# The output projection's weights in slots of 1 MB, each issued when the slot two ahead of it has landed

## The chip, the cores and the metric

One Trainium2 chip. The same program runs on all 8 of its cores, each with its own 32 of the 256 tokens as the rows that it finishes, and with its own copy of all inputs. The metric is the device time of one execution in microseconds, of the slowest core; a kernel's time is the median of several executions.

## The reference, cut to what matters

One residual layer of a hybrid encoder with 2048 channels: RMSNorm, one combined input projection, three branches (latent attention, causal pooling, gated linear attention), each projected back to 2048 channels and merged with sigmoid gates, then the output projection, the residual and a final RMSNorm.

```python
h = rmsnorm(x, norm_g)
proj = h @ w_in                                  # 2048 x 13392
...
ys = jnp.stack([y_a, y_b, y_c], axis=2)
p = jnp.einsum('bsnw,nwd->bsnd', ys, w_branch)   # three times 1024 x 2048
g = jax.nn.sigmoid(gates.reshape(B, S, N_BRANCH, D) + b_merge)
merged = jnp.sum(g * p, axis=2)
return x + merged @ w_out                        # 2048 x 2048, then the final rmsnorm
```

All weights are float32. The output projection's matrix `w_out` is 16 MB.

## The kernel before, in words

Every core reads all the weights once, in the order in which they are used, and nothing is kept for a second use. The weights go through one buffer in SBUF, `ring`, of 22,528 float32 columns on 128 partitions (11.5 MB). The list `STREAM` (line 86) cuts them into 71 slots: 16 of the first part of `w_in` ("a"), 16 of its second part ("g"), those of the small matrices between them, four of 2 MB for each branch's projection, eight of 1 MB ("vc"), and at the end `w_out`.

`ring_places` (line 92) gives each slot its place in the ring, one behind the other and round again, and in `ROOM_AFTER` the number of slots that must have been used before this one may be written: the last of the older ones that it overlaps, or the one 15 places back, since there are 16 landing semaphores (`LANDINGS`).

SyncE issues all the slots from one queue, in the order of `STREAM` (line 328). Before a slot it waits for `slot_used` to reach `ROOM_AFTER`, and for nothing else. TensorE waits for a slot's landing semaphore in `slot` (line 350), multiplies with it, and counts `slot_used` up. A transfer raises its semaphore by 16 in all, and every wait is for the full 16, that is for the whole slot.

`w_out` is cut like this before the change: six slots "out" of 2 MB, which hold two rows of the matrix (16 KB in one piece) on each partition, three slots "row" of 1 MB with one row (8 KB) on each partition, and two halves "last" of 0.5 MB, whose pieces are 1 KB long. Row block kt of the matrix (kt from 0 to 15) is 128 of its rows: 2k and 2k+1 come in slot "out" k, 12 to 14 in the "row" slots, and 15 in "last".

The computation around it: the branches are projected by `project_slot` (line 357), branch 2 last (line 625). VectorE and ScalarE merge and turn the result (`merged_done`, `mergedT_done`), TensorE adds the residual (line 632), and then `out_row` (line 641) multiplies one row block into the two banks of the output: 8 matmuls, which the profile counts as 16. The last block follows in two halves (line 658), each with its sum of squares on ScalarE (line 755), and then come the final norm and two stores of 128 KB.

In slot numbers: branch 2 is 56 to 59, "out" is 60 to 65, "row" 66 to 68, "last" 69 and 70. "out" 0 may be written once 56 slots have been used, "out" 5 once 60 have, "row" 0 once 62 have, and the two halves once 63 have. After the change the "row" slots are 60 to 74 and the halves 75 and 76; "row" 0 needs 55 slots used, "row" 2 needs 56, "row" 14 needs 64.

Of the kernel before, what the change touches and what calls it, by code (L numbers as in the profile page):

```python
# [29 lines left out]
P = 128  # L30
D = 2048
# [3 lines left out]
G4 = P // OWN  # L35
CHUNK = 64
EPS = 1e-6
HEADS, NOPE, ROPE, DV = 8, 128, 64, 128
HALF = ROPE // 2
QW = NOPE + ROPE  # L40
LORA = 512
G_HEADS, G_DK, G_DV, G_RANK, G_TAU = 4, 128, 256, 16, 16.0
WINDOWS = (2, 4, 8, 16)
GROUPS = 4
WIDTH = 1024
NEG = -1e30
KT = D // P
LT = LORA // P
NCOL = 512
# [13 lines left out]
RING = 22528  # L63
LANDINGS = 16
PAGED = ("g", "uq", "pool", "uk", "uv")
PAIRED = ("branch0", "branch1", "branch2", "out")
A_COLS = C_VC
G_COLS = G_RANK + WIDTH + 3 * D
A_KROPE, A_ZA, A_Q, A_K = C_KROPE, C_ZA, C_QC, C_QC + LORA
G_ZC, G_GATES = G_RANK, G_RANK + WIDTH  # L70
SLOTS = {"a": (KT, 1, A_COLS), "g": (KT, 1, G_COLS), "vc": (8, 2, WIDTH), "uq": (4, 1, HEADS * QW),
         "uk": (1, HEADS, LORA), "uv": (2, 2, WIDTH), "pool": (1, 2 * GROUPS, 256), "out": (6, 2, D), "row": (3, 1, D), "last": (2, G4, NCOL // 2)}
for _n in range(3):
    SLOTS[f"branch{_n}"] = (4, 2, D)

# [1 line left out]
def _all(name):  # L77
    return [(name, k) for k in range(SLOTS[name][0])]


def _some(name, first, end):
# [3 lines left out]

STREAM = (_all("a") + _some("g", 0, 3) + _all("uq") + _some("g", 3, 5) + _all("pool") + _all("uk") + _some("g", 5, 10) + _all("uv")
          + _some("g", 10, KT) + _all("branch1") + _some("branch0", 0, 2) + _all("vc") + _some("branch0", 2, 4)
          + [s for name in ("branch2", "out", "row", "last") for s in _all(name)])
AT = {slot: n for n, slot in enumerate(STREAM)}


def ring_places():
# [82 lines left out]
def trunk_kernel(nc, x, positions, consts, mask, rows, spread, gains, gate_w, small_w, w_in, mla_w_uq, mla_w_ukT, mla_w_uv,  # L175
# [4 lines left out]
        "vc": w_in_d[:, :, C_VC:C_VC + WIDTH],  # L180
        "uq": mla_w_uq.rearrange("(t p) n -> p t n", p=P),
        "uk": mla_w_ukT, "uv": mla_w_uv.rearrange("(t p) n -> p t n", p=P),
        "pool": pool_w.rearrange("g (t p) n -> p (g t) n", p=P), "out": w_out.rearrange("(k p t) n -> p k (t n)", p=P, t=2),
        "row": w_out[D - 4 * P:D, :].rearrange("(k p t) n -> p k t n", k=2, t=2),
        "last": w_out[D - 2 * P:D, :].rearrange("(p t) (j h n) -> p t h j n", t=2, j=G4, h=2)[:, 1],
    }
    for n in range(3):
# [2 lines left out]
    with ExitStack() as ctx:  # L190
# [81 lines left out]
        slot_landed = [sem(f"slot_landed{k}") for k in range(LANDINGS)]  # L272
        x_landed = [sem(f"x_landed{k}") for k in range(TB)]
        slot_used, const_landed, rows_landed = (sem("slot_used"), sem("const_landed"), sem("rows_landed"))
# [49 lines left out]
        @block.sync  # L324
        def _(sp):
            for tb in range(TB):
                sp.dma_start(x_tok[:, tb, :], x[tb * P:(tb + 1) * P, :]).then_inc(x_landed[tb], 16)
            for s, (name, k) in enumerate(STREAM):
                n, kts, cols = SLOTS[name]
                if ROOM_AFTER[s]:  # L330
                    sp.wait_ge(slot_used, ROOM_AFTER[s])
                dst, src = ring[:, PLACE[s]:PLACE[s] + kts * cols], source[name]
                if name == "row":
                    sp.dma_start(dst, src[:, k // 2, k % 2]).then_inc(slot_landed[s % LANDINGS], 16)
                elif name == "last":
                    sp.dma_start(dst.rearrange("p (t n) -> p t n", t=kts), src[:, k]).then_inc(slot_landed[s % LANDINGS], 16)
                elif name in PAIRED:
                    sp.dma_start(dst, src[:, k]).then_inc(slot_landed[s % LANDINGS], 16)
                else:
                    sp.dma_start(dst.rearrange("p (t n) -> p t n", t=kts), src[:, k * kts:(k + 1) * kts]).then_inc(slot_landed[s % LANDINGS], 16)  # L340
            sp.wait_ge(y_done, 1)
            sp.dma_start(out[:, 0:256], y_out[:, 0:256]).then_inc(stored, 16)
            sp.wait_ge(stored, 32)
# [3 lines left out]
        def _(pe):  # L347
            mm = nc.tensor.matmul

            def slot(name, k):  # L350

                n, kts, cols = SLOTS[name]
                s = AT[name, k]
                pe.wait_ge(slot_landed[s % LANDINGS], 16 * (s // LANDINGS + 1))
                return ring[:, PLACE[s]:PLACE[s] + kts * cols].rearrange("p (t n) -> p t n", t=kts)
# [20 lines left out]
            for tb in range(TB):  # L376
                pe.wait_ge(x_landed[tb], 16)
                pe.wait_ge(diag_done, tb + 1)
                for q in range(4):
                    for n in range(4):  # L380
                        kt = 4 * q + n
                        last = mm(bank[TURN_BANKS[tb][q]][:, n * P:(n + 1) * P], x_tok[:, tb, kt * P:(kt + 1) * P], rstd_diag[:, tb, :], start=True, stop=True)  # L382
# [4 lines left out]
            for q in range(4):  # L387
                pe.wait_ge(hT_done, q + 1)
                for n in range(4):
                    kt = 4 * q + n  # L390
                    last = mm(bank[TURN_BANKS[0][q]][:, n * P:(n + 1) * P], x_tok[:, 1, kt * P:(kt + 1) * P], band_norm, start=True, stop=True)  # L391
# [13 lines left out]
            for kt in range(KT):  # L405
                first, end = kt == 0, kt == KT - 1
                w = slot("a", kt)[:, 0]
# [17 lines left out]
                for h in range(G_HEADS):  # L425
                    last = mm(bank[K_BANKS[h // 2]][:, h % 2 * SEQ:(h % 2 + 1) * SEQ], w[:, A_K + h * G_DK:A_K + (h + 1) * G_DK], hT[:, kt, :],  # L426
                              start=first and h % 2 == 0, stop=end and h % 2 == 1)
# [37 lines left out]
            for n in range(2):  # L465
                for m in range(2):
                    for tb in range(TB):
                        last = nc.tensor.transpose(bank[n][:, (TB * m + tb) * P:(TB * m + tb + 1) * P],
                                                   c_tok[:, tb, (2 * n + m) * P:(2 * n + m + 1) * P], ident)
# [9 lines left out]
            for tb in range(TB):  # L479
                last = mm(bank[0][0:ROPE, tb * P:(tb + 1) * P], k_rope[:, tb].rearrange("p s f -> p (s f)"), ident, start=True, stop=True)  # L480
# [3 lines left out]
            for n in range(2):  # L484
                last = nc.tensor.transpose(bank[2][:, n * P:(n + 1) * P], pooled[:, n * P:(n + 1) * P], ident)
# [11 lines left out]
            for m in range(2):  # L497
                last = mm(bank[1][0:ROPE, (2 + m) * P:(3 + m) * P], q_rope[:, m].rearrange("p s f -> p (s f)"), ident, start=True, stop=True)
# [4 lines left out]
            w = slot("pool", 0)  # L503
            for kt in range(2):
                for g in range(GROUPS):
                    last = mm(bank[2][group(g), 0:256], pooledT[:, kt, group(g)], w[:, 2 * g + kt, :], start=kt == 0, stop=kt == 1)
            last.then_inc(slot_used, 1)
            pe.wait_ge(qT_done, 2)
            w = slot("uk", 0)
            for m in range(2):  # L510
                for j in range(G4):
                    last = mm(bank[m][group(j), :], qnT[:, m, group(j)], w[:, 2 * j + m, :], start=True, stop=True)
# [4 lines left out]
            for m in range(2):  # L517
                pe.wait_ge((q_lat_low, q_lat_high)[m], 1)
                for kt in range(LT):
                    last = nc.tensor.transpose(bank[(2, 0)[m]][:, kt * P:(kt + 1) * P], q_lat[:, m, kt * P:(kt + 1) * P], ident)  # L520
# [7 lines left out]
            for m in range(2):  # L528
# [6 lines left out]
                for j in range(G4):  # L535
                    last = mm(bank[1][group(j), part], ones[0:1, 0:OWN], mask_row, start=False, stop=True)
# [7 lines left out]
            for tb in range(TB):  # L544
                for m in range(2):
                    n = TB * tb + m
# [15 lines left out]
            w = [slot("uv", k) for k in range(2)]  # L562
# [78 lines left out]
            def out_row(kt, w):  # L641

                for h in range(2):
                    for j in range(G4):
                        last = mm(bank[OUT_BANKS[h]][group(j), 0:256], mT[:, kt % 4, group(kt // 4)], w[:, j * NCOL + h * 256:j * NCOL + (h + 1) * 256],  # L645
                                  start=False, stop=False)
                return last

            for k in range(SLOTS["out"][0]):
                w = slot("out", k)  # L650
                out_row(2 * k, w[:, 0])
                out_row(2 * k + 1, w[:, 1]).then_inc(slot_used, 1)
            for k in range(SLOTS["row"][0]):
                out_row(KT - 4 + k, slot("row", k)[:, 0]).then_inc(slot_used, 1)
            for h in range(2):
                w = slot("last", h)
                for j in range(G4):
# [429 lines left out]
```

## Time and profile before

| | |
|---|---|
| median of 3 runs | 493.24 us (493.14 to 495.82) |
| the profiled execution | 493.0 us |
| its span, first to last instruction, slowest core (core 4) | 491.2 us |
| spans of the eight cores | 489.4 to 491.2 us |
| outside the span | 1.8 us |
| TensorE busy | 329.0 us (67%) |
| DMA queue q1 (all the weights) | 162.27 MB, 97.0% of 16 engines' span |
| HBM read over the span | 331 GB/s |

Each row of the profile is of the slowest core. A DMA share of 1.00 means that all 16 DMA engines of the core had a packet under way; it can come out a little over 1, since packets overlap. The windows view gives that share and the GB/s moved for any stretch of time. The timeline shows for each instruction how long its engine had been idle before it and what released it; "SPq" is SyncE's own queue, whose rows are DMA issues. The time to landing runs from the issue until the whole transfer is there.

### The profile page before, as it was taken

The page shows a single profiled execution, that of the slowest core. Times are in us where ns is not written, and L with a number is a line of the kernel's source. Part 1 is how long each engine was busy: PE and PEld are TensorE (multiplying, and loading weights), DVE is VectorE, ACT ScalarE, POOL GpSimd, SP SyncE. Part 2 cuts the span into 40 slices and gives each one's busy share as a digit, 9 for nine tenths or more (in the row PEclk, how much of TensorE's full clock was granted, in tenths as well). Part 3 has the DMA queues.
Part 4 walks back from the last instruction along what each step waited for, and adds up shares of the span by engine and source line. Part 5 has one row for each costly group of instructions (what it writes and reads, how often), then busy time and mean ns, then how long its engine had stood idle before and what let it go on. Part 6 is the DMA issues. An engine that isn't in the chain of part 4 may idle for free.

```text
span 491.2 us, 4911 instructions; the slowest of 8 cores (489.4 to 491.2 us)
## 1 busy us (share of the span) xinstructions
PE 329.0 (67%) x2260; PEld 151.5 (31%) x2260; DVE 41.3 (8%) x87; ACT 35.2 (7%) x65; POOL 31.3 (6%) x81
## 2 busy tenths in 40 slices
PE   0999988879785373526949257664679835565564
PEld 0955544435442121202414222111135511112222
DVE  0610000000003000000001000000611101010001
ACT  2100010000002000000110000000620000000001
POOL 0088300000001000000000000000000000000000
PEclk9999998999897975977967665566756856568575
DMA  8999999999999999999999999999999999999992
GB/s 223 334 341 335 344 346 343 343 332 346 345 344 344 334 359 346 337 341 335 345 346 336 353 323 351 352 334 341 336 355 324 328 341 354 340 338 342 339 329 94
DMA packets 14248, 163.00 MB, mean 332 GB/s; under 512 B 1529, under 2 KB 3966, under 8 KB 7054
## 3 DMA queue, kind: packets, MB, share of 16 engines
q1 hardware_dynamic: 13600, 162.27, 97.0%
q10 hardware_dynamic: 626, 0.40, 0.3%
q8 instruction: 18, 0.29, 0.2%
q14 instruction: 4, 0.03, 0.0%
HBM read 162.41 MB, written 0.26 MB: 331 GB/s over the span
## 4 chain that ended last, share of the span: by engine, by line
DMA 57%; PE 23%; issue 17%; ACT 1%; SPq 1%; POOL 0%; POOLq 0%; DVE 0%; DVEq 0%; ACTq 0%
DMA ring<-w_in_dram 46%; DMA ring<-mla_w_uv_dram 5%; PE bank L451 5%; DMA ring<-w_branch_dram 4%; PE bank L411 3%; PE bank L426 3%; PE bank L364 2%; PE bank L382 2%; DMA x_tok<-x_dram 2%; PE bank L421 1%; PE bank L445 1%; PE bank L419 1%; PE bank L532 1%; PE bank L391 1%; PE bank L599 1%
## 5 line engine op out<-in xcount | busy, mean ns | idle before, releaser
L451 PE MATMUL bank<-ring,h_own 128*32 128x512 f32 x384 | 75.1, 853 | 0.0
L445 PE MATMUL bank<-h_all,ring 128*16 128x256 f32 x32 | 14.6, 553 | 73.7 <-DMA ring<-w_in_dram 73.6
L411 PE MATMUL bank<-ring,h_all 128*128 128x512 f32 x64 | 38.9, 693 | 12.9 <-DMA ring<-w_in_dram 12.9
L645 PE MATMUL bank<-ring,h_all 128*32 128x256 f32 x240 | 23.8, 563 | 17.3 <-DMA ring<-w_out_dram 16.8
L451 PEld LDWEIGHTS bank<-ring,h_own 128*32 128x32 f32 x384 | 21.2, 150 | 37.3 <-issue 36.3
L426 PE MATMUL bank<-h_all,ring 128*128 128x256 f32 x128 | 31.9, 392 | 0.0
L445 PEld LDWEIGHTS bank<-h_all,ring 128*16 128x16 f32 x32 | 2.0, 103 | 83.3 <-DMA ring<-w_in_dram 78.2
L447 PE MATMUL bank<-ring,h_own 128*32 128x256 f32 x128 | 26.1, 564 | 0.0
L426 PEld LDWEIGHTS bank<-h_all,ring 128*128 128x128 f32 x128 | 23.0, 189 | 9.1 <-issue 6.6
L364 PE MATMUL bank<-ring,ycT 128*32 128x512 f32 x64 | 14.6, 1060 | 10.3 <-DMA ring<-w_branch_dram 10.3
L414 PEld LDWEIGHTS bank<-ring,h_all 128*128 128x128 f32 x64 | 13.5, 212 | 18.1 <-issue 17.3
L645 PEld LDWEIGHTS bank<-ring,h_all 128*32 128x32 f32 x240 | 9.6, 152 | 30.8 <-DMA ring<-w_out_dram 22.0
L382 PE MATMUL bank<-rstd_diag,x_tok 128*128 128x128 f32 x64 | 9.0, 311 | 13.0 <-DVE rstd_diag L777 13.0
L364 PE MATMUL bank<-ring,ybT 128*32 128x512 f32 x64 | 11.9, 882 | 7.8 <-DMA ring<-w_branch_dram 7.8
L411 PEld LDWEIGHTS bank<-ring,h_all 128*128 128x128 f32 x64 | 10.5, 203 | 20.0 <-DMA ring<-w_in_dram 17.7
L421 PE MATMUL bank<-ring,h_own 128*32 128x512 f32 x128 | 16.6, 592 | 0.0
L364 PE MATMUL bank<-ring,yaT 128*32 128x512 f32 x64 | 12.5, 925 | 6.0 <-DMA ring<-w_branch_dram 6.0
L364 PE MATMUL bank<-ring,h_all 128*32 128x256 f32 x128 | 10.6, 487 | 6.2 <-DMA ring<-w_in_dram 5.4
L971 POOL TENSOR_SCALAR scan_mem<-scan_mem 128x96 f32<-128x96 f32 x29 | 13.1, 453 | 2.5
L382 PEld LDWEIGHTS bank<-rstd_diag,x_tok 128*128 128x128 f32 x64 | 8.8, 226 | 13.0 <-issue 13.0
L1027 POOL TENSOR_TENSOR zc<-zc,row_all 128x256 f32<-128x256 f32 x1 | 0.7, 728 | 184.7 <-ACT zc L731 184.7
L414 PE MATMUL bank<-ring,h_all 128*128 128x64 f32 x64 | 11.7, 267 | 0.0
(185 smaller groups left out, 247.8 us busy)
## 6 DMA issues: line engine op xcount, KB each, us to landing
ring<-w_in_dram SPq DMA_DIRECT2D x16, 3592.0 KB, 26.2
ring<-w_in_dram SPq DMA_DIRECT2D x16, 2592.0 KB, 24.6
ring<-w_branch_dram SPq DMA_DIRECT2D x12, 2048.0 KB, 23.8
ring<-w_out_dram SPq DMA_DIRECT2D x6, 2048.0 KB, 26.8
ring<-w_in_dram SPq DMA_DIRECT2D x8, 1024.0 KB, 24.0
ring<-mla_w_uq_dram SPq DMA_DIRECT2D x4, 768.0 KB, 19.6
ring<-w_out_dram SPq DMA_DIRECT2D x3, 1024.0 KB, 25.4
x_tok<-x_dram SPq DMA_DIRECT2D x2, 1024.0 KB, 10.2
```

The costliest lines, as they stand in the source:

```text
L364: last = mm(dst[group(j), 0:width], stationary(kt, j), w[:, t, j * width:(j + 1) * width], start=kt == 0 and not opened, stop=kt == n * kt ...
L382: last = mm(bank[TURN_BANKS[tb][q]][:, n * P:(n + 1) * P], x_tok[:, tb, kt * P:(kt + 1) * P], rstd_diag[:, tb, :], start=True, stop=True)
L391: last = mm(bank[TURN_BANKS[0][q]][:, n * P:(n + 1) * P], x_tok[:, 1, kt * P:(kt + 1) * P], band_norm, start=True, stop=True)
L411: mm(bank[tb], tokens, w[:, LORA:2 * LORA], start=first, stop=end)
L414: mm(bank[KR_BANK][:, KR_AT[tb]:KR_AT[tb] + ROPE], tokens, w[:, A_KROPE:A_ZA], start=first and tb == 0, stop=end and tb == 1)
L421: mm(bank[4][group(j), :].rearrange("p (s n) -> p s n", s=2), h_own[:, kt, :], w_z[:, 0:3:2, j * 256:(j + 1) * 256], start=first, stop=end)
L426: last = mm(bank[K_BANKS[h // 2]][:, h % 2 * SEQ:(h % 2 + 1) * SEQ], w[:, A_K + h * G_DK:A_K + (h + 1) * G_DK], hT[:, kt, :], start=first ...
L445: mm(bank[LR_BANK][0:G_RANK, 0:SEQ], w[:, 0:G_RANK], hT[:, kt, :], start=first, stop=end)
L447: mm(bank[ZC_BANK][group(j), 0:256], h_own[:, kt, :], w[:, G_ZC + j * 256:G_ZC + (j + 1) * 256], start=first, stop=end)
L451: last = mm(bank[GATE_BANKS[n]][group(j), :], h_own[:, kt, :], w[:, at:at + NCOL], start=first, stop=end)
L645: last = mm(bank[OUT_BANKS[h]][group(j), 0:256], mT[:, kt % 4, group(kt // 4)], w[:, j * NCOL + h * 256:j * NCOL + (h + 1) * 256], start=F ...
L971: step(g.tensor_scalar(o, i0, s0, None, op0))
```

## The change

`w_out` now comes in 15 slots "row" of 1 MB, row block kt on its own in slot kt, and the same two halves "last". The 2 MB slots "out" are gone. From the third "row" slot on, SyncE waits not only for room but also for the landing semaphore of an earlier slot: `landed_before` goes back from the slot over those that may still be under way, until they add up to 1 MB or more, and takes the slot in front of them. For "row" k that is "row" k-2; for both halves it is "row" 13.

```diff
-PAIRED = ("branch0", "branch1", "branch2", "out")
+PAIRED = ("branch0", "branch1", "branch2")
...
-         "uk": (1, HEADS, LORA), "uv": (2, 2, WIDTH), "pool": (1, 2 * GROUPS, 256), "out": (6, 2, D), "row": (3, 1, D), "last": (2, G4, NCOL // 2)}
+         "uk": (1, HEADS, LORA), "uv": (2, 2, WIDTH), "pool": (1, 2 * GROUPS, 256), "row": (15, 1, D), "last": (2, G4, NCOL // 2)}
...
-          + [s for name in ("branch2", "out", "row", "last") for s in _all(name)])
+          + [s for name in ("branch2", "row", "last") for s in _all(name)])
...
+LEAD_FROM, LEAD_BYTES = AT["row", 1], 1 * 2 ** 20
+
+
+def landed_before(s):
+
+    under_way = 0
+    for n in range(s - 1, -1, -1):
+        if under_way >= LEAD_BYTES:
+            return n
+        under_way += SLOTS[STREAM[n][0]][1] * SLOTS[STREAM[n][0]][2] * P * 4
+    return None
...
-        "pool": pool_w.rearrange("g (t p) n -> p (g t) n", p=P), "out": w_out.rearrange("(k p t) n -> p k (t n)", p=P, t=2),
-        "row": w_out[D - 4 * P:D, :].rearrange("(k p t) n -> p k t n", k=2, t=2),
+        "pool": pool_w.rearrange("g (t p) n -> p (g t) n", p=P),
+        "row": w_out.rearrange("(k p t) n -> p k t n", p=P, t=2),
...
                 if ROOM_AFTER[s]:
                     sp.wait_ge(slot_used, ROOM_AFTER[s])
+                if s > LEAD_FROM:
+                    whole = landed_before(s)
+                    sp.wait_ge(slot_landed[whole % LANDINGS], 16 * (whole // LANDINGS + 1))
...
-            for k in range(SLOTS["out"][0]):
-                w = slot("out", k)
-                out_row(2 * k, w[:, 0])
-                out_row(2 * k + 1, w[:, 1]).then_inc(slot_used, 1)
             for k in range(SLOTS["row"][0]):
-                out_row(KT - 4 + k, slot("row", k)[:, 0]).then_inc(slot_used, 1)
+                out_row(k, slot("row", k)[:, 0]).then_inc(slot_used, 1)
```

SyncE's queue from the last slots of branch 2 to the end of the program, before the change (w_out_dram is the matrix, 128x4096 a slot of two rows, 128x2048 one of a single row, 128x4x256 a half of the last block):

```order
14 L338 DMA ring<-w_branch_dram 128x4096 [waits slot_used] x6
15 L338 DMA ring<-w_out_dram 128x4096 [waits slot_used] x6
16 L334 DMA ring<-w_out_dram 128x2048 [waits slot_used] x3
17 L336 DMA ring<-w_out_dram 128x4x256 [waits slot_used] x2
18 L342 DMA out_dram<-y_out 128x256 [waits y_done]
```

The same stretch of SyncE's queue after the change:

```order
14 L354 DMA ring<-w_branch_dram 128x4096 [waits slot_used] x6
15 L350 DMA ring<-w_out_dram 128x2048 [waits slot_used] x2
16 L350 DMA ring<-w_out_dram 128x2048 [waits slot_landed12,slot_used]
17 L350 DMA ring<-w_out_dram 128x2048 [waits slot_landed13,slot_used]
18 L350 DMA ring<-w_out_dram 128x2048 [waits slot_landed14,slot_used]
...
28 L350 DMA ring<-w_out_dram 128x2048 [waits slot_landed8,slot_used]
29 L352 DMA ring<-w_out_dram 128x4x256 [waits slot_landed9,slot_used] x2
30 L358 DMA out_dram<-y_out 128x256 [waits y_done]
```

Eleven issues for `w_out` have become seventeen, and fifteen of them wait for a landing; nothing stands behind them in the queue but the store of the output.

TensorE at the beginning of `out_row`'s work, before the change (h_all holds the merged and turned activations):

```order
290 L635 MATMUL bank<-const,h_all 128x128 x4
291 L645 MATMUL bank<-ring,h_all 32x256 [waits slot_landed12,mergedT_done]
292 L645 MATMUL bank<-ring,h_all 32x256 x15
293 L645 MATMUL bank<-ring,h_all 32x256 [waits slot_landed13]
294 L645 MATMUL bank<-ring,h_all 32x256 x15
```

And after the change:

```order
290 L651 MATMUL bank<-const,h_all 128x128 x4
291 L661 MATMUL bank<-ring,h_all 32x256 [waits slot_landed12,mergedT_done]
292 L661 MATMUL bank<-ring,h_all 32x256 x7
293 L661 MATMUL bank<-ring,h_all 32x256 [waits slot_landed13]
294 L661 MATMUL bank<-ring,h_all 32x256 x7
```

The matmuls and their order are the same; TensorE now stops for a landing after every 8 of them and not after every 16.

## Rows read from the trace of the kernel before

**Rows 1.** The page: the span, and the DMA busy share in 40 slices.

```profile
span 491.2 us, 4911 instructions; the slowest of 8 cores (489.4 to 491.2 us)
...
DMA  8999999999999999999999999999999999999992
```

**Rows 2.** The page: the chain that ended last, by engine.

```profile
DMA 57%; PE 23%; issue 17%; ACT 1%; SPq 1%; POOL 0%; POOLq 0%; DVE 0%; DVEq 0%; ACTq 0%
```

**Rows 3.** The page: DMA issues of w_out, KB each, us from issue to landing.

```profile
ring<-w_out_dram SPq DMA_DIRECT2D x6, 2048.0 KB, 26.8
...
ring<-w_out_dram SPq DMA_DIRECT2D x3, 1024.0 KB, 25.4
```

**Rows 4.** Timeline, PE, 435 to 485 us: start, length, work, idle before and releaser.

```profile
435.99 3.64 PE L364 MATMUL bank<-ring,ycT 128*32 128x512 f32 x16 [1.94 <-DMA ring<-w_branch_dram]
...
443.52 3.35 PE L645 MATMUL bank<-ring,h_all 128*32 128x256 f32 x32 [0.52 <-DVE h_all L930]
...
448.44 1.93 PE L645 MATMUL bank<-ring,h_all 128*32 128x256 f32 x32 [1.57 <-DMA ring<-w_out_dram]
...
454.42 3.64 PE L645 MATMUL bank<-ring,h_all 128*32 128x256 f32 x32 [4.04 <-DMA ring<-w_out_dram]
...
461.10 3.64 PE L645 MATMUL bank<-ring,h_all 128*32 128x256 f32 x32 [3.04 <-DMA ring<-w_out_dram]
...
466.63 3.64 PE L645 MATMUL bank<-ring,h_all 128*32 128x256 f32 x32 [1.89 <-DMA ring<-w_out_dram]
...
473.18 4.48 PE L645 MATMUL bank<-ring,h_all 128*32 128x256 f32 x48 [2.90 <-DMA ring<-w_out_dram]
...
482.15 1.93 PE L645 MATMUL bank<-ring,h_all 128*32 128x256 f32 x16 [1.26 <-DMA ring<-w_out_dram]
...
484.85 0.20 PEld L658 LDWEIGHTS bank<-ring,h_all 128*32 128x32 f32 x8 [0.80 <-DMA ring<-w_out_dram]
```

**Rows 5.** Timeline, SyncE's issues (SPq): start of the first, us to the last.

```profile
0.73 0.85 SPq L327 DMA_DIRECT2D x_tok<-x_dram  x2
...
414.78 32.49 SPq L338 DMA_DIRECT2D ring<-w_out_dram  x6
450.44 8.02 SPq L334 DMA_DIRECT2D ring<-w_out_dram  x3
458.49 1.10 SPq L336 DMA_DIRECT2D ring<-w_out_dram  x2
```

**Rows 6.** Windows, core 4: the stage before w_out, and the last seven microseconds.

```profile
core 4: us, PE busy (x) PEld busy (x) DVE busy (x) ACT busy (x) POOL busy (x), PEclk, DMA share, GB/s
420.00:440.00 20.00, 12.49 (x56) 1.77 (x48) 0.23 (x1) 0.00 (x0) 0.00 (x0) 0.51 0.99 342
478.00:479.00 1.00, 0.00 (x0) 0.00 (x0) 0.00 (x0) 0.00 (x0) 0.00 (x0) 1.00 0.87 248
479.00:480.00 1.00, 0.28 (x8) 0.19 (x12) 0.00 (x0) 0.00 (x0) 0.00 (x0) 1.00 0.92 305
480.00:481.00 1.00, 0.89 (x16) 0.22 (x8) 0.00 (x0) 0.00 (x0) 0.00 (x0) 0.78 0.66 242
481.00:482.00 1.00, 0.00 (x0) 0.00 (x0) 0.00 (x0) 0.00 (x0) 0.00 (x0) 0.50 0.40 146
482.00:483.00 1.00, 0.85 (x8) 0.40 (x12) 0.00 (x0) 0.00 (x0) 0.00 (x0) 0.50 0.27 94
483.00:484.00 1.00, 1.00 (x16) 0.49 (x12) 0.00 (x0) 0.00 (x0) 0.00 (x0) 0.50 0.14 50
484.00:485.00 1.00, 1.00 (x16) 0.20 (x12) 0.00 (x0) 0.00 (x0) 0.00 (x0) 0.50 0.11 35
```

**Rows 7.** Windows, core 4, at the start of the program.

```profile
1.00:2.00 1.00, 0.00 (x0) 0.00 (x0) 0.12 (x1) 0.00 (x0) 0.00 (x0) 1.00 0.17 16
2.00:3.00 1.00, 0.00 (x0) 0.00 (x0) 0.00 (x0) 0.00 (x0) 0.00 (x0) 1.00 0.64 156
```

**Rows 8.** The store of the output (y_out, two transfers of 128 KB).

```profile
DMA to landing us min/median/max: 1.7/2.0/2.3
```

**Rows 9.** The loads of the tokens (x_tok, two transfers of 1 MB).

```profile
DMA to landing us min/median/max: 8.7/10.2/11.7
```

## The prediction, as it stood before the run

> **What bounds the kernel now.** I read the page first, then the chain of waits, the DMA issues, the timeline of TensorE and SyncE around w_out, and last the DMA share in short windows. The page has the DMA engines at nine tenths or more from the second slice to the last but one [rows 1], and the chain that ended last is DMA for 57% of the span, more than twice TensorE's 23% [rows 2]. So the time is set by how fast the weights come in, up to the last one, and by the fixed work behind it.
>
> In w_out's stage TensorE stands before nearly every slot and is released by a landing [rows 4]. From 448.44 to 473.18 us that is four slots of 2 MB in 24.74 us: 6.19 us each, 3.09 us per MB, 339 GB/s. The output's last half lands at about 484.85 us; the span ends at 491.2, 6.35 us later.
>
> SyncE is far ahead. It has issued the last byte at 458.49 + 1.10 = 459.6 us [rows 5], 25 us before that byte lands, and the time from issue to landing of a w_out slot is 26.8 us [rows 3]. At 3.09 us per MB that is 26.8 / 3.09 = 8.7 MB under way at any time.
>
> The last windows show something that the 40 slices hide [rows 6]. The share is 0.99 in the stage before, and over the last seven microseconds it is 0.87, 0.92, 0.66, 0.40, 0.27, 0.14, 0.11. Every engine has the same share of the queue, yet some run out at 479 us and the last works until 484.85. What is missing to 1.00 is 0.13 + 0.08 + 0.34 + 0.60 + 0.73 + 0.86 + 0.89 = 3.63 us; without the 0.15 us after the end it is 3.5 us. That is how far ahead of the last engine the average one is. If the leads are spread evenly, they go from 0 to 7.0 us.
>
> **What the change does, part by part.**
>
> *More issues.* Six more for w_out, at 0.43 us each by the pair of x_tok issues (0.85 us for two) [rows 5]. SyncE has nothing else to do there: nothing. Behind its waits stands only the store of the output, which waits for the end anyway.
>
> *TensorE.* The same matmuls in the same order; it stops after every 8 and not every 16. A row block takes it 1.93 us at the lower clock (the row at 482.15 us, with the granted clock at 0.50 in its window) [rows 4, 6], under the 3.09 us in which one lands. It comes to w_out at 443.52 us, released by the merge and not by a landing; blocks 0 and 1 are there by then. It does both by 447.4, then block 2, and meets block 3 at about 449. Nothing on the path, and the last landing is again a half of 0.5 MB with the same 6.35 us behind it: nothing.
>
> *8 KB pieces for 16 KB.* The three single rows have this form already, and from "out" 5's landing at 473.18 us to that of the third row at 482.15 [rows 4] they took 8.97 us for 3 MB, 2.99 us per MB. Nothing.
>
> *The window.* From "row" 2 on at most 2 MB are under way and not 8.7. Two questions: does the last engine ever run dry, and what do the others lose?
>
> The delay from a whole landing to the first byte of the slot that it releases: SyncE issues 0.07 us after its wait is over (TensorE's matmuls end at 448.44 + 1.93 = 450.37, the issue is at 450.44) [rows 4, 5]. The first issue of the program is at 0.73 us, and the DMA share is 0.17 in the window from 1 to 2 us and 0.64 in the next [rows 5, 7], so the first bytes move at about 2.0: 1.27 us. The stores of 128 KB land 1.7 us after their issue at the least [rows 8]; less 1.27 and 128 KB at 339 GB/s (0.39) that leaves no more than 0.3 us for the receipt, with rounding. Together 0.07 + 1.27 + 0.3 = 1.65 us. The engine that was last still has the next slot in hand, 3.09 us of work. So it never runs dry, and 2 x 3.09 - 3.09 - 1.65 = 1.44 us are left over.
>
> The join, when row 0 is whole. Branch 2's last slot lands at 435.99 [rows 4], row 0 3.09 us later, at 439.1. An engine with a lead over 3.09 us has by then finished rows 0 and 1 and stands idle until row 2 starts, 1.35 us after the landing (without the receipt). Its idle time is its lead less 1.75 us; over leads from 0 to 7.0 the mean is 5.25 x 5.25 / 2 / 7.0 = 1.97 us. Afterwards no lead is over 1.75 us, and the mean of what is left is 3.5 - 1.97 = 1.53 us, which is lost at the end. The sum is 3.5 us, the same as before: idle time is only taken earlier. The last engine works without a break in both kernels, and it ends sooner only if it runs faster while others are idle. In the tail it hardly does: GB/s over share is 342 / 0.99 = 345 in the full stage and 367, 365, 348, 357, 318 from 480 us on [rows 6], 6% more at the best. So bounds of this term are 0 and, if all the freed bandwidth went to the engines behind, -(3.5 - 0.9) = -2.6 us (leads up to 1.75 us left at the end cost 0.9). I take 0, as those windows say.
>
> The steps. The four 2 MB slots took 5.98, 6.68, 5.53 and 6.55 us [rows 4]. Before, a short step repays a long one. With a short window a late engine can hold the others up. If nothing were repaid, the excess over 6.19 is (0.49 + 0.36) / 4 = 0.21 us per 2 MB, times 7.5 for the 15 MB is 1.6 us. Since 0.49 is well under the 1.44 us of slack, most of it is repaid: between 0 and 1.6 I take 0.5.
>
> The sum, against the profiled execution's own 493.0 us (its span 491.2 and 1.8 around it; the median is 493.24): 493.0 + 0 + 0.5 = **493.5 us**, no change.
>
> **The rivals.**
>
> *The skew is really won.* With the engines held in step the freed bandwidth is used, by the others or by the core that shares the memory, and the tail goes: 493.0 - 2.6 = 490.4 us. For it: the tail of 3.5 us is plain in the windows. Against: the 3 to 6% above.
>
> *The delay is nearer to three microseconds under load.* The delay of 1.65 us is from an idle chip. The only 1 MB transfers into an empty queue are the two of x_tok, and the first took 8.7 us [rows 9]; less 3.09 of data that would be a delay of 5.6. Halfway between 1.65 and 5.6 is 3.6 us, over the 3.09 in hand, and the period becomes (3.6 + 3.09) / 2 = 3.35 us for 3.09: 15 x 0.26 = 3.9 us more, 496.9 us. The Trainium skill's HBM Reference, under Latency, speaks for this rival: an access takes 0.2 us on average and 2 us at high load. By that page the delay would be 1.65 + 1.8 = 3.45 us and the time, an estimate, 493.0 + 15 x 0.18 = 495.7 us. No row here shows the delay under load, because the queue never ran dry.
>
> *The window is too small.* This one ends on the other side. Place: SyncE between the landing of row k-2 and the first byte of row k, with every engine dry. It decides from the point where a slot takes over 2 x 3.09 = 6.18 us from issue to landing. At the 8.7 us of x_tok the period is 4.35 us: 15 x 1.26 = 18.9 us, 511.9 us, the far end. Halfway, at 7.4 us, it is 3.7: 15 x 0.61 = 9.2 us, 502.2 us. Against it: at 0.73 us all loads of the program begin at once, those of ScalarE's queue among them.
>
> *The wait does nothing,* because row k-2 has landed whenever there is room for row k: 493.0 us. Against: there is room for row 2 when 56 slots are used, as for "out" 0 before, issued at 414.78 [rows 5], and row 0 lands at 439.1.
>
> **How the numbers follow.** No change, 493.5 us: 0.55, its own range 492 to 495. The skew won, 490.4: 0.16. The longer delay, 496.9: 0.13. The window too small, from 498 up: 0.13. The wait idle: 0.03. A measurement of this kernel can tell about 1%, 4.9 us, from no change. The skew won stays within that unless memory also runs better with a short queue; I leave 0.05 for faster by over 1% out of its 0.16. Slower by over 1% is the window's 0.13 and 0.03 from the longer delay. The rest is 0.79. For 8 times in 10 the range reaches down to 490.3 and up to 499.0, part of the way into the last case.
>
> **What would show it.** The time from issue to landing of the "row" slots: about 6 us and not 26.8. SyncE's w_out issues spread over 439 to 479 us, each released by a landing. The DMA share dips for some 4 us around 439, by 2 us in sum, stays at 0.97 or more until 478, and falls from full to nothing within 2 us rather than 7. Landings of w_out 3.09 us apart; 3.3 or more would be one of the two delay cases, and dips of the share in every period with it. The last landing at 484 to 486 us. If it comes before 483, the skew was worth something; if after 489, the window was too small.

## The result, and the profile after

The changed kernel takes 499.18 us (498.72 to 500.19, 4 runs) against 493.19 us of the kernel before in the same comparison (492.69 to 495.82, 4 runs): ratio 1.011, 95% interval 1.0087 to 1.0134. It is slower, by 5.4 us by the ratio and 6.0 us by the medians, and in the profiled executions the slowest core's span went from 491.2 [rows 1] to 496.9 us.

The page of the changed kernel: its span, the DMA share and the GB/s in 40 slices, and the issues of single rows.

```profile
span 496.9 us, 4932 instructions; the slowest of 8 cores (492.7 to 496.9 us)
...
DMA  8999999999999999999999999999999999979994
GB/s 233 331 342 339 339 338 347 335 349 333 351 342 345 330 355 341 335 344 347 344 340 337 339 345 347 348 334 344 342 335 331 333 344 339 335 256 283 319 307 142
...
ring<-w_out_dram SPq DMA_DIRECT2D x15, 1024.0 KB, 6.9
```

The share has a dent in the 36th slice (435 to 447 us), which holds the start of w_out, and is back at nine tenths in the 37th. GB/s falls to 256 and 283 in these two. The median time from issue to landing is 6.9 us where it was 26.8 and 25.4 [rows 3]: the wait does what it says.

SyncE's waits in the changed kernel (us in total, times, the longest):

```profile
SPq L347 <- DMA ring<-w_out_dram: 62.3, 14, 23.5
```

Fourteen of the fifteen waits ended with a landing; the second half waits for the same one as the first and follows at once. They took 62.3 us in all, in a queue that has nothing else to do.

TensorE's timeline in the changed kernel (start, length, work, idle before it and the releaser):

```profile
436.51 1.92 PE L380 MATMUL bank<-ring,ycT 128*32 128x512 f32 x16 [2.54 <-DMA ring<-w_branch_dram]
...
442.45 4.25 PE L661 MATMUL bank<-ring,h_all 128*32 128x256 f32 x48 [0.52 <-DVE h_all L942]
448.76 1.07 PE L661 MATMUL bank<-ring,h_all 128*32 128x256 f32 x16 [2.07 <-DMA ring<-w_out_dram]
453.72 1.94 PE L661 MATMUL bank<-ring,h_all 128*32 128x256 f32 x16 [3.89 <-DMA ring<-w_out_dram]
...
480.39 1.93 PE L661 MATMUL bank<-ring,h_all 128*32 128x256 f32 x16 [1.49 <-DMA ring<-w_out_dram]
...
487.05 1.94 PE L661 MATMUL bank<-ring,h_all 128*32 128x256 f32 x16 [1.78 <-DMA ring<-w_out_dram]
489.43 1.08 PE L670 MATMUL bank<-ring,h_all 128*32 128x256 f32 x8 [0.45 <-DMA ring<-w_out_dram]
490.83 1.08 PE L670 MATMUL bank<-ring,h_all 128*32 128x256 f32 x8 [0.31 <-DMA ring<-w_out_dram]
```

Rows 0 to 2 are done in one go from 442.45 us. Row 3 lands at 448.76, row 4 at 453.72, row 14 at 487.05, the halves at 489.43 and 490.83. Set against the timeline of before [rows 4], from branch 2's last slot to the last half:

| stretch, by its last landing | after, us | before or at 3.09 us per MB, us | difference |
|---|---|---|---|
| branch 2's last slot lands | 436.51 | 435.99 | +0.5 |
| rows 0 to 3 (4 MB) | 12.25 | 12.36 | -0.1 |
| rows 4 to 14 (11 MB) | 38.29 | 34.0 | +4.3 |
| the two halves (1 MB) | 3.78 | 2.70 (482.15 to 484.85) | +1.1 |
| the last half to the end of the span | 6.07 | 6.35 | -0.3 |

The sum is +5.5 with these roundings, of the 5.7 us between the spans. Eleven periods of 38.29 / 11 = 3.48 us stand where there were 3.09: that is the largest part, on this core. They are not alike: the first, from 448.76 to 453.72 us, takes 4.96 us, and the ten others 3.33 on average. In a second profile of this kernel, on another chip ("the changed kernel again", below), row 3 lands at 457.86 us, row 4 at 461.61 and row 14 at 496.64: the first takes 3.75 us and the ten others 3.50. So the average repeats, 3.48 and 3.53, but not how it is divided. The next question is what makes a period long.

Windows of the changed kernel, core 3 (us, busy times by engine, granted clock, DMA share, GB/s). This view counts a packet with all its time and bytes in the window in which it starts. That matters little in windows of 10 us, and explains shares over 1 in short ones:

```profile
436.00:438.00 2.00, 1.49 (x16) 0.42 (x16) 0.00 (x0) 0.00 (x0) 0.00 (x0) 1.00 0.57 229
438.00:440.00 2.00, 0.44 (x6) 0.00 (x0) 1.38 (x2) 0.00 (x0) 0.00 (x0) 1.00 0.36 152
440.00:442.00 2.00, 1.89 (x20) 1.02 (x20) 0.03 (x1) 0.38 (x1) 0.00 (x0) 0.88 0.37 102
442.00:444.00 2.00, 1.55 (x16) 0.79 (x20) 0.40 (x1) 0.00 (x0) 0.00 (x0) 0.50 1.02 401
448.00:450.00 2.00, 1.07 (x16) 0.42 (x16) 0.00 (x0) 0.00 (x0) 0.00 (x0) 1.00 0.81 160
450.00:460.00 10.00, 3.87 (x32) 1.19 (x32) 0.00 (x0) 0.00 (x0) 0.00 (x0) 0.59 0.98 307
460.00:470.00 10.00, 5.80 (x48) 1.79 (x48) 0.00 (x0) 0.00 (x0) 0.00 (x0) 0.50 0.96 310
470.00:480.00 10.00, 5.80 (x48) 1.78 (x48) 0.00 (x0) 0.00 (x0) 0.00 (x0) 0.50 0.96 319
488.00:490.00 2.00, 1.55 (x20) 0.30 (x12) 0.00 (x0) 0.00 (x0) 0.00 (x0) 0.50 0.94 331
```

The same stage in the kernel before, core 4:

```profile
450.00:460.00 10.00, 4.02 (x40) 1.38 (x32) 0.00 (x0) 0.00 (x0) 0.00 (x0) 0.66 1.01 342
460.00:470.00 10.00, 7.01 (x64) 2.78 (x64) 0.00 (x0) 0.00 (x0) 0.00 (x0) 0.50 0.98 329
470.00:478.00 8.00, 4.76 (x52) 2.06 (x48) 0.00 (x0) 0.00 (x0) 0.00 (x0) 0.77 0.99 341
```

From 436 to 442 us the share is 0.57, 0.36 and 0.37, which is 2 x (0.43 + 0.64 + 0.63) = 3.4 us of all engines. That is the join: the stretch in which most engines stand idle until row 2 is issued. The prediction had 2 us for it, in four. After it the share is back at 0.96 to 0.98, but the bandwidth isn't: 307, 310 and 319 GB/s, a mean of 312, where the kernel before has 337. That is 7% less, of which idle engines are 3% (0.97 for 0.99 on average); for the rest, the packets under way take longer. In the second profile of this kernel both parts are larger: shares of 0.92, 0.91 and 0.93 and 293, 273 and 292 GB/s from 460 to 490 us. At the very end the other side of the change shows: 0.94 in the last window before the landing at 490.83, where before the share had run down over 7 us [rows 6]. The tail is gone, and it isn't worth what it cost.

### The profile page after: what moved, and what is told of

The parts are those of the page before. It is cut to its first block, busy times and chain, and to the rows that moved or that the text cites. A ratio compares the mean times of both kernels' runs of the same rounds, so it can differ in the third digit from the quotient of the medians.

```text
span 496.9 us, 4932 instructions; the slowest of 8 cores (492.7 to 496.9 us)
## 1 busy us (share of the span) xinstructions
PE 318.3 (64%) x2260; PEld 145.5 (29%) x2260; DVE 41.2 (8%) x87; ACT 35.2 (7%) x65; POOL 31.3 (6%) x81
## 4 chain that ended last, share of the span: by engine, by line
DMA 57%; PE 23%; issue 19%; ACT 1%; POOL 0%; POOLq 0%; SPq 0%; DVE 0%; DVEq 0%; ACTq 0%
DMA ring<-w_in_dram 46%; DMA ring<-mla_w_uv_dram 5%; PE bank L467 5%; DMA ring<-w_branch_dram 4%; PE bank L427 3%; PE bank L442 3%; PE bank L398 2%; DMA x_tok<-x_dram 2%; PE bank L380 1%; PE bank L437 1%; PE bank L461 1%; PE bank L626 1%; PE bank L435 1%; PE bank L548 1%; PE bank L407 1%
## 5 line engine op out<-in xcount | busy, mean ns | idle before, releaser
L467 PE MATMUL bank<-ring,h_own 128*32 128x512 f32 x384 | 72.1, 825 | 0.0
L427 PE MATMUL bank<-ring,h_all 128*128 128x512 f32 x64 | 35.1, 631 | 15.6 <-DMA ring<-w_in_dram 15.6
L661 PE MATMUL bank<-ring,h_all 128*32 128x256 f32 x240 | 26.6, 591 | 20.5 <-DMA ring<-w_out_dram 19.9
L380 PE MATMUL bank<-ring,ycT 128*32 128x512 f32 x64 | 11.8, 878 | 11.1 <-DMA ring<-w_branch_dram 11.1
L398 PE MATMUL bank<-rstd_diag,x_tok 128*128 128x128 f32 x64 | 10.2, 339 | 12.3 <-DVE rstd_diag L789 12.3
L437 PE MATMUL bank<-ring,h_own 128*32 128x512 f32 x128 | 16.7, 592 | 0.0
L430 PEld LDWEIGHTS bank<-ring,h_all 128*128 128x128 f32 x64 | 12.1, 190 | 15.6 <-issue 14.8
L427 PEld LDWEIGHTS bank<-ring,h_all 128*128 128x128 f32 x64 | 9.6, 190 | 23.4 <-DMA ring<-w_in_dram 19.6
L380 PE MATMUL bank<-ring,h_all 128*32 128x256 f32 x128 | 11.0, 486 | 8.2 <-DMA ring<-w_in_dram 7.4
L380 PE MATMUL bank<-ring,ybT 128*32 128x512 f32 x64 | 9.7, 734 | 8.0 <-DMA ring<-w_branch_dram 8.0
L398 PEld LDWEIGHTS bank<-rstd_diag,x_tok 128*128 128x128 f32 x64 | 10.1, 254 | 12.2 <-issue 12.2
L983 POOL TENSOR_SCALAR scan_mem<-scan_mem 128x96 f32<-128x96 f32 x29 | 13.1, 453 | 2.5
L829 DVE COPY mixT<-bank 128x512 f32<-128x512 f32 x2 | 1.3, 686 | 117.7 <-PE bank L442 117.7
```

The source lines that it names most:

```text
L380: last = mm(dst[group(j), 0:width], stationary(kt, j), w[:, t, j * width:(j + 1) * width], start=kt == 0 and not opened, stop=kt == n * kt ...
L427: mm(bank[tb], tokens, w[:, LORA:2 * LORA], start=first, stop=end)
L430: mm(bank[KR_BANK][:, KR_AT[tb]:KR_AT[tb] + ROPE], tokens, w[:, A_KROPE:A_ZA], start=first and tb == 0, stop=end and tb == 1)
L437: mm(bank[4][group(j), :].rearrange("p (s n) -> p s n", s=2), h_own[:, kt, :], w_z[:, 0:3:2, j * 256:(j + 1) * 256], start=first, stop=end)
L467: last = mm(bank[GATE_BANKS[n]][group(j), :], h_own[:, kt, :], w[:, at:at + NCOL], start=first, stop=end)
L983: step(g.tensor_scalar(o, i0, s0, None, op0))
```

## The experiments

Times differ from chip to chip (the kernel before took 501.54, 501.35 and 496.14 us on the three chips below), so each kernel is compared by its ratio to the kernel before on its own chip. All but the last are edits of the changed kernel. The last column is the median of all the w_out slots of one size, and is left out where the waits hold for only a part of them.

| kernel | under way | waits | ratio, 95% interval | issue to landing, us |
|---|---|---|---|---|
| rows without waits | ring | none | 0.9998 (0.9983 to 1.0013) | 30.0 |
| one slot | 1 MB | 15 | 1.0711 (1.0682 to 1.0739) | 5.2 |
| changed, again | 2 MB | 15 | 1.0115 (1.0093 to 1.0137) | 7.0 |
| half slots | 2 MB | 28 | 1.0117 (1.0096 to 1.0138) | 7.4 |
| two slots, late | 2 MB | 5 | 1.0045 (1.0025 to 1.0065) | |
| one join | 2 MB, once | 1 | 1.0061 (1.0043 to 1.0079) | |
| three slots | 3 MB | 15 | 1.0006 (0.9986 to 1.0025) | 9.5 |
| three slots, late | 3 MB | 8 | 1.0013 (0.9999 to 1.0027) | |
| one join, three | 3 MB, once | 1 | 1.0011 (0.9999 to 1.0023) | |
| four slots | 4 MB | 15 | 1.0001 (0.9989 to 1.0013) | 12.4 |
| pairs, two under way | 4 MB | 9 | 1.0023 (1.0006 to 1.0041) | 13.1 |

**Rows without waits.** Are the pieces to blame, or the waits?

```diff
-LEAD_FROM, LEAD_BYTES = AT["row", 1], 1 * 2 ** 20
+LEAD_FROM, LEAD_BYTES = len(STREAM), 1 * 2 ** 20
```

> The changed kernel's slots of single rows, without any of its waits for a landing. Theory A (the waits cost the time: the period is half of the time from issue to landing, 6.9 us for a slot in the changed kernel): the queue is deep again, w_out lands at 3.09 us per MB, no change from before, 493 us, ratio 1.00, with the tail of about 7 us back in the DMA share. Theory B (pieces of 8 KB instead of 16 KB are read more slowly, for GB/s fell to 310 while the DMA share stayed at 0.97): the time stays near that of the changed kernel, 498 to 499 us, ratio 1.010, and GB/s in w_out's stage at 310.

Measured: 0.9998, no change. Windows of this kernel, core 2:

```profile
450.00:460.00 10.00, 7.49 (x84) 3.30 (x80) 0.43 (x1) 0.38 (x1) 0.00 (x0) 0.74 1.00 335
460.00:480.00 20.00, 11.23 (x104) 3.56 (x100) 0.00 (x0) 0.00 (x0) 0.00 (x0) 0.55 0.99 330
486.00:488.00 2.00, 0.92 (x12) 0.04 (x4) 0.00 (x0) 0.00 (x0) 0.00 (x0) 0.50 0.68 246
488.00:490.00 2.00, 1.80 (x16) 0.59 (x16) 0.00 (x0) 0.00 (x0) 0.00 (x0) 0.50 0.33 124
490.00:492.00 2.00, 1.49 (x20) 0.64 (x20) 0.00 (x0) 0.00 (x0) 0.00 (x0) 0.50 0.16 57
```

335 and 330 GB/s in w_out's stage, and the tail of before: 0.68, 0.33, 0.16. Theory B falls: 8 KB pieces cost nothing that can be told. All of the loss belongs to the waits.

**Three slots under way.**

```diff
-LEAD_FROM, LEAD_BYTES = AT["row", 1], 1 * 2 ** 20
+LEAD_FROM, LEAD_BYTES = AT["row", 1], 2 * 2 ** 20
```

> Three slots of 1 MB may be under way instead of two; all else as changed. Theory A: the same path of 3.8 us (6.9 less 3.09 of data) lies over three slots, (3.8 + 3.09) / 3 = 2.3 us, under the 3.09 that memory allows, so 3.09 us per MB; 492 to 493 us, ratio 0.998 to 1.00, the tail shorter than before the change. Theory B: 498 to 499 us. Theory C (the join, when all engines are brought into step, costs most of it: 3.4 engine-microseconds per engine from 436 to 442 us): a wider window makes the join smaller by one slot, 494 to 495 us.

Measured: 1.0006, no change. Issue to landing is 9.5 us, three periods of 3.17. Windows of core 4:

```profile
450.00:460.00 10.00, 8.08 (x89) 3.51 (x84) 0.42 (x1) 0.38 (x1) 0.00 (x0) 0.73 0.99 292
460.00:480.00 20.00, 10.90 (x99) 3.48 (x96) 0.00 (x0) 0.00 (x0) 0.00 (x0) 0.57 1.00 341
486.00:488.00 2.00, 0.76 (x8) 0.40 (x12) 0.00 (x0) 0.00 (x0) 0.00 (x0) 0.50 0.96 311
488.00:490.00 2.00, 1.18 (x12) 0.20 (x4) 0.00 (x0) 0.00 (x0) 0.00 (x0) 0.50 0.92 289
490.00:492.00 2.00, 1.45 (x16) 0.61 (x18) 0.00 (x0) 0.00 (x0) 0.00 (x0) 0.50 0.78 274
492.00:494.00 2.00, 2.00 (x24) 0.54 (x16) 0.09 (x1) 0.47 (x2) 0.00 (x0) 0.50 0.08 27
```

One megabyte more, and the time is that of before again. The tail is short too: 0.96, 0.92, 0.78 where the kernel without waits has 0.68, 0.33, 0.16. The expected gain of the shorter tail did not come: the last engine ends when it did, the others only later. But the stage isn't free of loss. From 450 to 460 us, behind the first waits, this kernel moves 292 GB/s at a share of 0.99, where the one without waits moves 335 on the same chip; from 460 us on it is at 341. That these 10 us cost about what the shorter tail brings would fit the unchanged time; no run shows the two apart.

**One slot under way.** The bare cost of a slot.

```diff
-LEAD_FROM, LEAD_BYTES = AT["row", 1], 1 * 2 ** 20
+LEAD_FROM, LEAD_BYTES = AT["row", 1], 0
```

> One slot under way: each slot is issued when the one before it has landed. This measures the bare time from issue to landing. Theory A with a fixed path of 3.8 us: 6.9 us per slot, 15 x 3.8 = 57 us over before, 550 us. Theory A2 (the fixed path is the 1.65 us of the idle chip, and the rest of the 6.9 us is that a slot's slowest engine takes longer than the average one): 1.65 + 3.09 + about 1 = 5.7 us per slot, 15 x 2.6 = 39 us, 532 us or less, since engines alone may run faster than in a full queue.

Measured: 1.0711, 35.7 us over before on that chip. Theory A's fixed path of 3.8 us is wrong (57 us expected); A2 is near, with 39 or less. TensorE's timeline, core 0, is released by four landings in a row:

```profile
460.29 1.94 PE L661 MATMUL bank<-ring,h_all 128*32 128x256 f32 x16 [2.98 <-DMA ring<-w_out_dram]
465.56 1.93 PE L661 MATMUL bank<-ring,h_all 128*32 128x256 f32 x16 [3.34 <-DMA ring<-w_out_dram]
470.76 1.93 PE L661 MATMUL bank<-ring,h_all 128*32 128x256 f32 x16 [3.27 <-DMA ring<-w_out_dram]
476.13 1.94 PE L661 MATMUL bank<-ring,h_all 128*32 128x256 f32 x16 [3.43 <-DMA ring<-w_out_dram]
```

Steps of 5.27, 5.20 and 5.37 us. And what happens in one of them, from the landing at 465.56 to that at 470.76, in windows of half a microsecond:

```profile
465.00:465.50 0.50, 0.00 (x0) 0.00 (x0) 0.00 (x0) 0.00 (x0) 0.00 (x0) 0.50 0.00 0
465.50:466.00 0.50, 0.44 (x6) 0.21 (x10) 0.00 (x0) 0.00 (x0) 0.00 (x0) 0.50 0.00 0
466.00:466.50 0.50, 0.50 (x12) 0.27 (x8) 0.00 (x0) 0.00 (x0) 0.00 (x0) 0.50 0.00 0
466.50:467.00 0.50, 0.50 (x12) 0.12 (x4) 0.00 (x0) 0.00 (x0) 0.00 (x0) 0.50 1.57 246
467.00:467.50 0.50, 0.50 (x8) 0.00 (x0) 0.00 (x0) 0.00 (x0) 0.00 (x0) 0.50 0.94 164
467.50:468.00 0.50, 0.00 (x0) 0.00 (x0) 0.00 (x0) 0.00 (x0) 0.00 (x0) 0.50 0.65 164
468.00:468.50 0.50, 0.00 (x0) 0.00 (x0) 0.00 (x0) 0.00 (x0) 0.00 (x0) 0.50 0.68 279
468.50:469.00 0.50, 0.00 (x0) 0.00 (x0) 0.00 (x0) 0.00 (x0) 0.00 (x0) 0.50 0.98 410
469.00:469.50 0.50, 0.00 (x0) 0.00 (x0) 0.00 (x0) 0.00 (x0) 0.00 (x0) 0.50 1.04 442
469.50:470.00 0.50, 0.00 (x0) 0.00 (x0) 0.00 (x0) 0.00 (x0) 0.00 (x0) 0.50 0.85 360
470.00:470.40 0.40, 0.00 (x0) 0.00 (x0) 0.00 (x0) 0.00 (x0) 0.00 (x0) 0.50 0.11 41
470.40:470.70 0.30, 0.00 (x0) 0.00 (x0) 0.00 (x0) 0.00 (x0) 0.00 (x0) 0.50 0.00 0
```

No packet starts from 465.0 to 466.5 us. The first are under way in the window that begins 0.94 us after the landing, and the last engine is quiet at about 470.4, 0.36 us before the next landing is seen. That path is 1.3 us; the prediction had 1.65. But the data takes 3.9 us and not 3.09. The packets that start in the first two microseconds amount to 246, 164, 164 and 279 GB/s, 213 on average, at a share of 0.96 on average. Only then is it 410 and 442, against 342 in a full stage [rows 6]. The lines also give the time of one packet of 8 KB. The 246 GB/s of the first half microsecond are 15 packets, and its share of 1.57 is 1.57 x 16 x 0.5 = 12.6 us of engine time, so 0.84 us each; in the next two windows it is 0.75 and 0.52, and from 468.0 us on 0.31 to 0.32. Engines that start from dry are slow at first, for about 1.5 us, and fast afterwards. No term of the prediction was for this.

**Two slots, but only from row 12 on.**

```diff
-LEAD_FROM, LEAD_BYTES = AT["row", 1], 1 * 2 ** 20
+LEAD_FROM, LEAD_BYTES = AT["row", 11], 1 * 2 ** 20
```

> The waits begin at row 12 instead of row 2: five of them in place of fifteen. Theory A: five periods at 0.39 us more (3.48 for 3.09) are 2 us, less what the shorter tail gives back; 493 to 495 us. Theory C (the join is the cost and comes once, wherever it stands): near the changed kernel, 497 to 499 us.

Measured: 1.0045, 2.3 us over before. Theory C in its pure form (the join is all, wherever it stands) falls, as it expected 1.008 or more. The number is Theory A's 2 us, but its account, five longer periods and nothing else, isn't borne out: there is a join here too, with a share of 0.59 from 470 to 480 us and 0.57 in the 2 us behind it, 5 us of all engines. Why five waits with a join cost no more than the join alone does in the kernel with one join below (2.3 against 3.1 us, on two chips, with intervals that overlap) stays open.

**The changed kernel again**, as a measure on the chip of the next kernels.

> The changed kernel once more, on the chip and beside the runs of the kernel before that the other kernels of this call share. All theories: ratio 1.011 as first measured, about 5.5 us over before, so that the experiments can be set against it on one chip.

Measured: 1.0115. The result holds on another chip.

**One join.** A single wait, for row 2; then everything is issued as room allows.

```diff
-                if s > LEAD_FROM:
+                if s == LEAD_FROM + 1:
```

> Only row 2 waits, for row 0 to land whole; from row 3 on everything is issued as room allows. This is the join alone, without the short window behind it. Theory A (each period with two slots under way costs 0.36 us, the join nothing, since the engine that was last has work all the time): 0 to 1 us over before, ratio 1.000 to 1.002, and since leads grow slowly the tail of the DMA share stays short, so it may even be 1 us under. Theory C (the join costs most of the 5.5 us): ratio 1.007 to 1.010.

Measured: 1.0061, 3.1 us, with half of the changed kernel's loss and one of its fifteen waits. Theory A missed: the join is not free. Neither is it "most of" the loss: 1.0115 - 1.0061 = 0.0054, 2.7 us, is left for the other fourteen. Windows of core 0:

```profile
444.00:446.00 2.00, 2.00 (x16) 0.44 (x16) 0.00 (x0) 0.00 (x0) 0.00 (x0) 0.66 0.64 246
446.00:448.00 2.00, 0.95 (x8) 0.00 (x0) 0.90 (x2) 0.00 (x0) 0.00 (x0) 0.50 0.37 156
448.00:450.00 2.00, 1.47 (x16) 0.66 (x16) 0.48 (x1) 0.00 (x0) 0.00 (x0) 0.50 0.32 94
450.00:452.00 2.00, 1.55 (x12) 0.73 (x4) 0.42 (x1) 0.38 (x1) 0.00 (x0) 0.50 1.02 356
452.00:454.00 2.00, 1.94 (x20) 0.99 (x24) 0.01 (x1) 0.00 (x0) 0.00 (x0) 0.50 0.98 217
454.00:460.00 6.00, 4.01 (x48) 1.49 (x40) 0.00 (x0) 0.00 (x0) 0.00 (x0) 0.78 1.00 281
460.00:480.00 20.00, 10.81 (x96) 3.53 (x96) 0.00 (x0) 0.00 (x0) 0.00 (x0) 0.50 0.99 329
```

The share is down from 444 to 450 us, by 3.3 us of all engines. Then it is 1.02, 0.98 and 1.00 with GB/s at 356, 217 and 281, though the queue is deep again: by 452.2 us SyncE has issued seven more slots. Only from 460 us on is it at 329. From 450 to 460 us that is 283 GB/s on average, where another kernel on this chip whose first wait isn't over yet (three slots from row 9 on, below) moves 333: 1.5 of the 3.1 us. So the loss behind the join isn't a short queue. The restart of engines that ran dry, as in the kernel with one slot, is the reading that fits, but no run shows it alone.

**Half slots.** 0.5 MB each, four under way; TensorE's loop takes half a row block per slot.

```diff
-LEAD_FROM, LEAD_BYTES = AT["row", 1], 1 * 2 ** 20
+LEAD_FROM, LEAD_BYTES = AT["row", 3], 3 * 2 ** 19
...
-        "row": w_out.rearrange("(k p t) n -> p k t n", p=P, t=2),
+        "row": w_out.rearrange("(k p t) (c n) -> p k t c n", p=P, t=2, c=2),
...
-            def out_row(kt, w):
+            def out_row(kt, c, w):
...
-                    for j in range(G4):
+                    for j in (2 * c, 2 * c + 1):
```

> w_out in slots of 0.5 MB (half of each row), four of them under way, so 2 MB as in the changed kernel, but a new one is issued each 0.5 MB. Theory A (what counts is how many bytes are under way while a slot's path of landing, issue and first byte runs: here 1.5 MB or more are left to move in that time instead of 1 MB): the period falls from 3.45 to about 3.1 to 3.2 us per MB, ratio 1.002 to 1.005. Theory D (each hand-over from one transfer to the next costs the engines something): twice as many hand-overs, 30 x 0.36 = 11 us over before, ratio 1.022.

Measured: 1.0117, the changed kernel's ratio. Both theories missed. What the two kernels share is the 2 MB under way. A finer release doesn't help, nor do twice as many transfers hurt, unless the two cancel, which no kernel separates; nor does one separate the pieces, 4 KB here.

**Three slots, from row 9 on.** Could a mild and late bound win the tail?

```diff
-LEAD_FROM, LEAD_BYTES = AT["row", 1], 1 * 2 ** 20
+LEAD_FROM, LEAD_BYTES = AT["row", 8], 2 * 2 ** 20
```

> Three slots under way, and the waits begin at row 9 only. Theory A: three slots cost little per period (GB/s in w_out's stage 320 to 329 against 335 with no wait, 0.1 us per MB), over 6 MB 0.6 us, and the tail, in which the average engine ended 4 us before the last without waits and 1 us before it with three slots, is short: ratio 0.996 to 1.000. Theory E (what the last engine loses in the windows is as much as the tail is worth, wherever they begin): ratio 1.000 as with three slots in the whole stage.

Measured: 1.0013 (0.9999 to 1.0027). No gain, as theory E had it.

**Four slots.**

```diff
-LEAD_FROM, LEAD_BYTES = AT["row", 1], 1 * 2 ** 20
+LEAD_FROM, LEAD_BYTES = AT["row", 1], 3 * 2 ** 20
```

> Four slots of 1 MB under way from row 4 on. Theory A (a slot alone takes 5.2 us from issue to landing, so 5.2 us of data, 1.7 MB, must be under way; 4 MB is more than twice that): ratio 1.000, issue to landing 12.4 us. Theory F (any bound on the lead costs, as the engines restart together): ratio 1.003 or more.

Measured: 1.0001. Issue to landing is 12.4 us, four periods of 3.10.

**One join with three slots.**

```diff
-                if s > LEAD_FROM:
-                    whole = landed_before(s)
+                if s == AT["row", 3]:
+                    whole = AT["row", 0]
```

> One join as in the earlier kernel with one join, but one slot later: row 3 waits until row 0 has landed, so 2 MB are still under way at the landing and not 1 MB. Theory A: most engines still have work (a lead of 6.6 us against 6.2 us in hand), the share of the DMA hardly dips, ratio 1.000 to 1.001, against 1.006 with one slot less. Theory F (a wait in SyncE's queue costs by itself, whatever is under way): ratio 1.006 again.

Measured: 1.0011 (0.9999 to 1.0023) against 1.0061 with one slot less. The wait as such costs nothing that can be told here; how much is left in the queue when it is passed makes the difference.

**Pairs, two under way.** The kernel before, cut as it was, with the change's wait.

```diff
+LEAD_FROM, LEAD_BYTES = AT["out", 1], 2 * 2 ** 20
...
+                if s > LEAD_FROM:
+                    whole = landed_before(s)
+                    sp.wait_ge(slot_landed[whole % LANDINGS], 16 * (whole // LANDINGS + 1))
```

> w_out cut as before the change (six slots of 2 MB, three of 1 MB, two halves), with the change's wait for the slot two in front, so that 4 MB are under way. Theory A: ratio 1.000; the wait costs nothing where 2 MB are left to move while it is passed. Theory F: ratio 1.003 or more.

Measured: 1.0023 (1.0006 to 1.0041): about 1 us, between what the two theories expected, and much less than the changed kernel's 1.0115 with the same rule and half the bytes. Why it isn't 1.000, as with four single rows, stays open. Its profile has a join as large as the changed kernel's: shares of 0.64, 0.38 and 0.37 from 444 to 450 us, 3.2 us of all engines. Yet from 450 to 460 us it moves 329 GB/s at 0.98, and the time is up by a fifth of the changed kernel's loss. So idle engines in a join don't by themselves bring the slow stretch behind it.

No version here beats the kernel before.

## Why the prediction was right or wrong

*What bounds the kernel, and the skew* held. The tail of the DMA share is in the kernel without waits as in the one before, and bounding the lead removes it.

*More issues, TensorE, 8 KB pieces* at nothing: held. The kernel without waits has all three and is at 0.9998.

*The delay* from a landing to the first byte, with the receipt, was put at 1.65 us. Measured with one slot under way, on eight cores at once, it is 0.94 + 0.36 = 1.3 us. So the rival by which the delay itself grows to 3 us or more isn't borne out in its mechanism, though its 496.9 us is not far off; the delay beside a second slot was not measured. The estimate of 3.45 us by the Trainium skill's HBM Reference, under Latency, was for this delay; the trace with one slot under way doesn't agree, with its 1.3 us, though the queue is dry there, so the page's high load isn't met. Whether the slow first pieces are that latency, no run shows.

*The step that failed* is the one on the window: that the last engine always has a slot in hand, and so keeps its pace, and that the join is only idle time taken earlier (0 us). The first half can't be read from these views, which don't tell the engines apart. The second is wrong: it took 3.09 us for the data of a slot whatever the state of the queue. With one slot under way the first two microseconds bring 213 GB/s, one join costs 3.1 us by itself, and with 2 MB under way the bandwidth stays at 307 to 319 GB/s at a share of 0.96 to 0.98 (273 to 293 at 0.91 to 0.93 in the second profile). A period became 3.48 us where 3.09 plus a little was forecast. The join's idle time was too small as well, 1.97 us for a measured 3.4. What makes engines slow behind a join stays open in part: the kernel with pairs idles as long and is hardly slowed.

*The steps* (0.5 us of at most 1.6): the periods cost 4.3 us on the slowest core, and uneven landings held back by the short window may be a part of it. The runs don't separate them from the slow restart.

*The bounds.* The prediction had a row that shows engines starting from dry: the first megabyte of the program, 8.7 us from issue to landing [rows 9], with 156 GB/s in its first full window at a share of 0.64 [rows 7]. It used it only for the far end, 511.9 us, and that is too far: one slot alone takes 5.2 us. The result lies between the two delay rivals (496.9 and 502.2) and far from the likeliest case of 493.5, whose own range ended at 495. On the median shown ahead of the prediction it is 1.011 x 493.24 = 498.7 us, just inside the stated range of 490.3 to 499.0; the 499.18 us as measured are just outside. That the range came this near is luck: its upper end was a part of the chance left for a window that is too small, and not the price of anything that happened. The point from which the last rival decides, 6.18 us from issue to landing, was right as arithmetic: with two slots under way it is 6.9, and 6.9 / 2 = 3.45 us is close to the average period of 3.48.

*The skew won* (490.4) came in no kernel: with three and four slots under way the tail is short and the time that of before. That the last engine doesn't end sooner for the others' waiting was argued in the prediction from the 3 to 6% in the tail's windows, and the times agree. It isn't shown apart from the slow stretch behind the first waits, which these kernels have as well.

## What to carry to other kernels

Before you shorten a deep DMA queue, measure one transfer alone: its time from issue to landing times the full bandwidth is what must be under way at least (here 5.2 us, 1.7 MB per core). In this kernel that was not enough, and near to twice as much was: 2 MB cost 1.1% of the time, 3 MB nothing that could be told. DMA engines that finish apart at the end look like time to be won; here holding the fast ones back didn't make the kernel faster, so look at when the last one ends, not at how long the others stand.

A DMA share near 1.00 says that packets are under way, not that they move at full speed: read it beside GB/s. And where a trace of before shows a resource in the state that a change will create, even only once and at the program's start, give that state a term of its own in the sum. Here the row pointed the right way, though its size (8.7 us) was well over the 5.2 us of one slot alone.

## What the runs showed of the hardware

DMA engines that restart together from dry moved 213 GB/s over the first 2 us, then 410 and 442 GB/s in windows of half a microsecond; a packet of 8 KB took 0.84 us at first and 0.31 us from 1.5 us on. After a single join, GB/s stayed at 217 and 281 for 8 us with the share at 0.98 to 1.00 and the queue deep. All eight cores run the same program and have their joins at the same place in it, so it could be the memory, the engines or both; no run has one core restart alone, and that stays open.
